# Squaring x's blocks as they land, and preparing the spatial weights within gate groups of a hybrid decoder layer

**Trace summary.** How to read it: one execution, slowest core, us unless ns; L and a number is a source line. 1 busy time by engine, 2 the same in 40 slices (tenths; PEclk the granted TensorE clock), 3 DMA queues, 4 the chain that set the end, 5 groups by cost and what they waited for, 6 DMA issues and landing times.

```text
span 553.1 us, 9080 instructions; the slowest of 8 cores (548.4 to 553.1 us)
## 1 busy us (share of the span) xinstructions
PE 489.0 (88%) x2906; PEld 236.2 (43%) x2954; DVE 280.2 (51%) x530; ACT 187.5 (34%) x538; POOL 134.2 (24%) x151
## 2 busy tenths in 40 slices
PE   0346799789999998999999999999999999999992
PEld 0333444334444466444444444444443444444442
DVE  1333315544101124655565766666768746855544
ACT  0555350012000015165652433455444543122122
POOL 5121500001000024001001110302002635577663
PEclk9956699989999999999999999999999999999998
DMA  8999999999999999999998885195999940654313
GB/s 225 226 261 205 161 157 157 157 170 164 166 164 155 164 130 145 162 153 157 155 162 111 110 117 80 12 143 111 170 153 235 171 155 20 247 190 152 153 78 153
DMA packets 55714, 85.13 MB, mean 154 GB/s; under 512 B 1482, under 2 KB 45666, under 8 KB 52468
## 3 DMA queue, kind: packets, MB, share of 16 engines
q0 software_dynamic: 49840, 55.61, 72.2%
q1 hardware_dynamic: 4500, 27.84, 14.3%
q10 hardware_dynamic: 1328, 1.09, 0.8%
HBM read 131.69 MB, written 8.45 MB: 253 GB/s over the span
## 4 chain that ended last, share of the span: by engine, by line
PE 60%; DMA 18%; DVE 8%; issue 6%; ACT 3%; POOL 2%; another core or an unknown queue 1%; DVEq 0%; ACTq 0%; POOLq 0%; SPq 0%
PE pp L972 58%; DMA ring<-w_in 7%; DMA vn<-w_ada 5%; DMA aT<-x 4%; DVE tnha L680 2%; DMA hTa<-ln_g 2%; PE pp L1100 1%; ACT atta L623 1%; DVE aT L677 1%; POOL hTa L508 1%; DVE pp L813 1%; POOL aT L482 1%; ACT tnha L642 1%; DVE sb_nmax L821 1%
## 5 line engine op out<-in xcount | busy, mean ns | idle before, releaser
L972 PE MATMUL pp<-hTa,ring 128*128 128x512 bf16 x747 | 170.9, 383 | 6.5 <-DVE hTa L677 2.4
L972 PEld LDWEIGHTS pp<-hTa,ring 128*128 128x128 bf16 x768 | 73.9, 99 | 97.3 <-issue 15.6
L972 PE MATMUL pp<-ring,aT 128*128 128x512 bf16 (+1 forms) x515 | 112.0, 372 | 2.9 <-DVE mrow L680 1.3
L972 PEld LDWEIGHTS pp<-ring,aT 128*128 128x128 bf16 x528 | 50.6, 98 | 59.7 <-issue 4.6
L614 ACT ACTIVATE atta<-atta,sb_rden 128x128 bf16<-128x128 bf16 x128 | 40.9, 390 | 92.7 <-DVE sb_rden L828 92.7
L972 PE MATMUL pp<-ring,hTa 128*128 128x512 bf16 x249 | 56.3, 379 | 0.7 <-issue 0.5
L623 ACT ACTIVATE atta<-pp,sb_nmax 128x129 bf16<-128x129 f32 x128 | 45.4, 369 | 30.7 <-DVE sb_nmax L821 30.7
L508 POOL TENSOR_TENSOR hTa<-hTa 128x512 f32<-128x512 f32 x31 | 51.2, 1670 | 13.9 <-DMA hTa<-x 9.0
L658 ACT ACTIVATE cacta<-hTa 128x512 bf16<-128x512 f32 (+1 forms) x32 | 20.0, 624 | 63.3 <-POOL hTa L508 62.9
L972 PEld LDWEIGHTS pp<-ring,hTa 128*128 128x128 bf16 x256 | 24.2, 98 | 30.6 <-issue 2.7
L380 POOL DMA_DIRECT2D ring<-w_ada x9 | 12.8, 1424 | 81.4 <-PE pp L972 81.0
(11 more groups left out here) (154 smaller groups left out, 533.1 us busy)
## 6 DMA issues: line engine op xcount, KB each, us to landing
ring<-w_ada POOLq DMA_DIRECT2D x9, 2048.0 KB, 41.6
ring<-w_in POOLq DMA_DIRECT2D x5, 2048.0 KB, 45.5
aT<-x SPq DMA_DIRECT2D x8, 1024.0 KB, 11.4
ring<-w_out POOLq DMA_DIRECT2D x4, 2048.0 KB, 29.2
hTa<-x SPq DMA_DIRECT2D x8, 1024.0 KB, 5.3
y<-hTa SPq DMA_DIRECT2D x7, 1024.0 KB, 4.3
vn<-w_ada POOLq DMA_DIRECT2D x3, 2048.0 KB, 54.1
ring<-w_in POOLq DMA_DIRECT2D x4, 1024.0 KB, 57.5
```

The lines of the kernel that those rows point to most:

```text
L972: return e.matmul(out, lhsT=lhs, rhs=rhs, start=start, stop=stop)
```

**Old kernel.**

| what | value |
|---|---|
| time, median of 2 runs | 555.05 us (554.09 to 556.02) |
| profiled execution, its own time | 554.68 us |
| its span on the slowest core (core 0) | 553.1 us |
| spans of all cores | 548.4 to 553.1 us |
| TensorE matmuls busy | 489.0 us, 88% of the span |
| VectorE, ScalarE, GpSimd busy | 280.2, 187.5, 134.2 us |
| mean granted TensorE clock, core 0 | 0.962 |
| bytes moved by DMA on core 0 | 85.13 MB, 154 GB/s on average |
| spatial weights' transfer | 512 KB, landed 31.3 us after its issue at 3.4 us |

**Reference program.**

```python
def chunked_spatial_gating(u, v, ln_g, ln_b, w_s, b_s):
    vn = layer_norm(v, ln_g, ln_b).reshape(B, nc, CHUNK, SGU_GROUPS, SGU_GROUP_DIM)
    w = w_s * causal[None]                      # 8 groups of 128 x 128, lower triangle
    mixed = jnp.einsum('gts,bnsgc->bntgc', w, vn) + b_s.T[None, None, :, :, None]
    return u * mixed.reshape(B, S, D_SGU)
...
mod = silu(c) @ w_ada + b_ada
shift, scale, gate = jnp.split(mod, 3, axis=-1)
h = rms_norm(x, norm_g) * (1.0 + scale[:, None, :]) + shift[:, None, :]
z = h @ w_in
q, k, v, g_attn, u, v_s, g_sgu = jnp.split(z, splits, axis=-1)
attn = sliding_window_sink_attention(q, k, v, sinks) * jax.nn.silu(g_attn)
sgu = chunked_spatial_gating(u, v_s, ln_g, ln_b, sgu_w, sgu_b) * jax.nn.silu(g_sgu)
x = x + gate[:, None, :] * (jnp.concatenate([attn, sgu], axis=-1) @ w_out)
return rms_norm(x, final_g)
```

**Change tried.** The small vectors are turned by TensorE behind block 1 of x, not ahead of block 0, and the tanh of c follows on ScalarE after its copy of block 1. ScalarE therefore waits for no vector ahead of its first square. The spatial weights leave the loop over x. They are loaded after the 13th modulation row, turned within group 21, summed within group 22, and combined with ln_b and sgu_b within group 25, each time in the pair of banks that the group does not fill, after step 7 of its 16. The causal mask is a multiplication on VectorE in place of a select on GpSimd. Wnat, Wtmp, bl and br share the memory of the gate rows in place of qT's and vn's.

```diff
+W_AT = {21: 0, 22: 1, 25: 2}
+W_KC = 7
...
+    Wnat = part(gate_a, 0, [8, 128], F32)
+    Wtmp = part(gate_a, 4096, [8, 128], F32)
+    bl = part(gate_a, 0, [1024], F32)
+    br = part(gate_a, 4096, [1024], F32)
...
@@ sync @@
-                    e.dma_start(out=br[1:2, :], in_=sb_d.unsqueeze(0)).then_inc(d_cst, 16)
-                    e.wait_ge(dve_su, 1)
-                    e.dma_start(out=bl[0:1, :], in_=lnb_d.unsqueeze(0)).then_inc(d_cst, 16)
...
+            e.wait_ge(pe_ada, 13)
+            e.dma_start(out=Wnat, in_=sw_d.rearrange("g t s -> t g s")).then_inc(d_w, 16)
+            e.wait_ge(dve_w, 2)
+            e.dma_start(out=bl[0:1, :], in_=lnb_d.unsqueeze(0)).then_inc(d_cst, 16)
+            e.wait_ge(pe_w, 2)
+            e.wait_ge(act_w, 1)
+            e.dma_start(out=br[1:2, :], in_=sb_d.unsqueeze(0)).then_inc(d_cst, 16)
@@ gpsimd @@
-                if b == 4:
-                    e.wait_ge(dve_su, 6)
-                    e.affine_select(out=Wtmp, in_=Wtmp, pattern=[[0, 8], [1, 128]], compare_op=ALU.is_ge, fill=0.0,
-                                    base=0, channel_multiplier=-1).then_inc(pool_su, 1)
@@ scalar @@
-            e.dma_start(out=Wnat, in_=sw_d.rearrange("g t s -> t g s")).then_inc(d_w, 16)
-            e.wait_ge(dve_su, 2)
-            e.activation(out=tT, in_=cT, func=AF.Tanh, scale=0.5).then_inc(act_su, 1)
...
-                if b == 5:
-                    e.wait_ge(pool_su, 16)
-                    copy(WT, Wtmp, 0.5).then_inc(act_su, 1)
-                if b == 6:
-                    mod_row(0, SC0 + 1, bank(6))
+                if b == 1:
+                    e.wait_ge(dve_su, 2)
+                    e.activation(out=tT, in_=cT, func=AF.Tanh, scale=0.5).then_inc(act_su, 1)
+            mod_row(0, SC0 + 1, bank(6))
             scale(0)
-            e.wait_ge(pe_su, 4)
-            copy(R.rearrange("p a b -> p (a b)"), pair(2), 0.5).then_inc(act_su, 1)
...
+                if g == 25:
+                    e.wait_ge(pe_w, 3)
+                    copy(R.rearrange("p a b -> p (a b)"), pair(1 - pr(g)), 0.5).then_inc(act_w, 1)
+                if g == 21:
+                    e.wait_ge(dve_w, 1)
+                    copy(WT, Wtmp, 0.5).then_inc(act_w, 1)
@@ vector @@
-                if b == 2:
-                    e.wait_ge(pe_su, 2)
-                    cp(Wtmp.rearrange("p a b -> p (a b)"), pair(2)).then_inc(dve_su, 1)
-                if b == 5:
-                    e.wait_ge(pe_su, 3)
-                    e.wait_ge(d_cst, 32)
-                    cp(br[0:1, :], pp[2][0:1, :]).then_inc(dve_su, 1)
...
+            def w_part(n, p):
+                if n == 0:
+                    e.wait_ge(pe_w, 1)
+                    tt(Wtmp, pp[p][:, :].rearrange("p (a b) -> p a b", a=8),
+                       mjc.unsqueeze(1).broadcast_to([128, 8, 128]), ALU.mult).then_inc(dve_w, 1)
+                    e.memset(bl[0:2, :], 1.0).then_inc(dve_w, 1)
+                if n == 1:
+                    e.wait_ge(pe_w, 2)
+                    e.wait_ge(act_w, 1)
+                    cp(br[0:1, :], pp[p][0:1, :]).then_inc(dve_w, 1)
@@ tensor @@
-            e.wait_ge(pool_su, 2)
-            e.wait_ge(d_c, 64)
-            col = 0
-            for src, k in ((c16, 16), (b48, 48), (ng16, 16), (lg8, 8)):
-                t = e.transpose(out=bank(7, col, col + k), in_=src, identity=identf[0:k, 0:k])
-                col += k
-            t.then_inc(pe_su, 1)
...
-                if b == 2:
-                    e.wait_ge(d_w, 16)
-                    for g in range(8):
-                        t = e.transpose(out=pp[2][:, sl(g)], in_=Wnat[:, g], identity=identf)
+                if b == 1:
+                    e.wait_ge(d_c, 64)
+                    col = 0
+                    for src, k in ((c16, 16), (b48, 48), (ng16, 16), (lg8, 8)):
+                        t = e.transpose(out=bank(7, col, col + k), in_=src, identity=identf[0:k, 0:k])
+                        col += k
                     t.then_inc(pe_su, 1)
-                if b == 5:
-                    e.wait_ge(pool_su, 16)
-                    for h in range(2):
-                        m = mm(bank(4 + h, 0, 512, p=(0, 1)), onec,
-                               Wtmp[:, 4 * h:4 * h + 4].rearrange("p a b -> p (a b)"), True, True)
-                    m.then_inc(pe_su, 1)
-                if b == 6:
-                    e.wait_ge(dve_su, 5)
-                    scale_row(0)
-                    e.wait_ge(dve_su, 7)
-                    for g in range(8):
-                        m = mm(pp[2][:, sl(g)], bl[0:2, sl(g)], br[0:2, sl(g)], True, True)
-                    m.then_inc(pe_su, 1)
+            e.wait_ge(dve_su, 4)
+            scale_row(0)
             scale_cols(0)
...
+            def w_part(n, p):
+
+                if n == 0:
+                    e.wait_ge(d_w, 16)
+                    for c in range(8):
+                        t = e.transpose(out=pp[p][:, sl(c)], in_=Wnat[:, c], identity=identf)
+                    t.then_inc(pe_w, 1)
+                if n == 1:
+                    for h in range(2):
+                        m = mm(bank(2 * p + h, 0, 512, p=(0, 1)), onec,
+                               Wtmp[:, 4 * h:4 * h + 4].rearrange("p a b -> p (a b)"), True, True)
+                    m.then_inc(pe_w, 1)
+                if n == 2:
+                    e.wait_ge(d_cst, 32)
+                    e.wait_ge(dve_w, 3)
+                    for c in range(8):
+                        m = mm(pp[p][:, sl(c)], bl[0:2, sl(c)], br[0:2, sl(c)], True, True)
+                    m.then_inc(pe_w, 1)
...
+                if g in W_AT and kc == W_KC:
+                    emptied(e, g - 1)
+                    w_part(W_AT[g], 1 - pr(g))
...
+                if g - 1 in W_AT:
+                    e.wait_ge(*((dve_w, 1), (dve_w, 3), (act_w, 2))[W_AT[g - 1]])
```

More of the change, by code:

```diff
@@ L139, in build_nc @@
     qT = part(qT_a, 0, [8, T], BF16)
-    Wnat = part(qT_a, 0, [8, 128], F32)
-    Wtmp = part(qT_a, 4096, [8, 128], F32)
     vn_a = arena("vn", 16384)
@@ L144, in build_nc @@
     sq = part(vn_a, 0, [D], BF16)
-    bl = part(vn_a, 4096, [1024], F32)
-    br = part(vn_a, 8192, [1024], F32)
     ring_a = arena("ring", 65536)
@@ L186, in build_nc @@
     kb = own("kb", [2], F32)
[L187 to L190, removed]
+    c16 = part(tnh_a, 0, [128], F32)[0:16]
+    b48 = part(tnh_a, 512, [128], F32)[0:48]
+    ng16 = part(tnh_a, 1024, [128], F32)[0:16]
+    lg8 = part(tnh_a, 1536, [128], F32)[0:8]
     cst = own("cst", [88], F32)
@@ L232, in sem @@
         return nc.alloc_semaphore(name)
-    d_c, d_cst, d_w, d_hp, d_gb, d_fg = sem("d_c"), sem("d_cst"), sem("d_w"), sem("d_hp"), sem("d_gb"), sem("d_fg")
+    d_c, d_cst, d_w, d_hp, d_gb, d_fg = sem("d_c"), sem("d_lnb_sgub"), sem("d_w"), sem("d_hp"), sem("d_gb"), sem("d_fg")
     d_h, dve_h9, act_hq, pool_hq = sem("d_halo"), sem("dve_halo"), sem("act_halosq"), sem("pool_halosq")
@@ L248, in build_nc @@
     dve_q, dve_k, dve_v, dve_ga, dve_gs, dve_u = sem("dve_q"), sem("dve_k"), sem("dve_v"), sem("dve_ga"), sem("dve_gs"), sem("dve_u")
+    pe_w, dve_w, act_w = sem("pe_w"), sem("dve_w"), sem("act_w")
     dve_hs, dve_cb, dve_us = sem("dve_shift"), sem("dve_corr"), sem("dve_ugate")
@@ L263, in build_nc @@
     tiles = [("sc0", 1, ()), ("q", 0, ()), ("sc1", 3, ()),
-             ("sc2", 1, ((pe_ada, 1),)), ("sc3", 5, ((act_sq, 8), (pe_su, 4))), ("u0", 4, XD),
+             ("sc2", 1, ((pe_ada, 1),)), ("sc3", 5, ((act_sq, 8),)), ("u0", 4, XD),
              ("u1", 3, ((pe_ada, 2),)), ("sh0", 1, ((pe_ada, 3),)), ("sh1", 5, ((pe_ada, 4),)),
@@ L683, in _ @@
             e.memset(shc, 0.0)
-            e.memset(bl, 1.0).then_inc(dve_su, 1)
-            e.wait_ge(pe_su, 1)
-            cp(cst, bank(7, 0, 88)).then_inc(dve_su, 1)
             e.wait_ge(pool_su, 2)
@@ L689, in _ @@
             cp(ident, identf).then_inc(dve_su, 1)
[L690 to L693, removed]
             def normal(b):
@@ L706, in _ @@
                 cp(hT[:, 8:16, sl(b + 1)], pair_bf(b % 2)[:, 8:16, :]).then_inc(dve_ev, 1)
+                if b == 1:
+                    e.wait_ge(pe_su, 1)
+                    cp(cst, bank(7, 0, 88)).then_inc(dve_su, 1)
                 if b == 2:
-                    e.wait_ge(pe_su, 2)
-                    cp(Wtmp.rearrange("p a b -> p (a b)"), pair(2)).then_inc(dve_su, 1)
-                if b == 5:
-                    e.wait_ge(pe_su, 3)
-                    e.wait_ge(d_cst, 32)
-                    cp(br[0:1, :], pp[2][0:1, :]).then_inc(dve_su, 1)
+                    e.wait_ge(act_su, 1)
+                    stt(cs, tT, 1.0, cT, ALU.add, ALU.mult).then_inc(dve_su, 1)
+                    e.wait_ge(dve_su, 3)
+                    cp(cact[:, :, 4], cs).then_inc(dve_su, 1)
             e.wait_ge(d_hp, 32)
@@ L857, in mix_add @@
                 if b == 0:
+                    e.wait_ge(act_w, 2)
                     e.wait_ge(d_gr[0], 32)
@@ L872, in _ @@
                 for k in steps(g, False):
```

(44 more changed lines are left out.)

**After the run.** Change in run time: +0.56%.

The kernel takes 558.99 us, against 555.65 us for the kernel before in the same runs: the ratio is 1.0056, with a 95% interval from 1.0039 to 1.0073, or 3.1 us slower. The profiled execution took 562.83 us. One of the executions, at 640 us, and some of those in the experiments ran with a low clock on a die; they are left out of all ratios and means. The slowest core of the profiled one spans 560.8 us, the other seven 553.8 to 556.4 us. The mean of the eight spans in this profile is 555.7 us, and was 550.7 in that of the kernel before.

What follows compares the result with a forecast made beforehand. The prediction took the opening 112 us as bound by transfers and the gate groups by TensorE. It summed 555.05 - 2.1 + 4.8 + 0.3 = 558.05 us, stated as 557.6 for possible tail slack, range 553 to 560.5.

Steps and rivals of the forecast that it cites:

- Cost of the moved work: In the gate groups on TensorE: weight sums 1.8, transposes 1.0 and outer products 2.0 us, together 4.8 us added.
- Wait for the borrowed banks: In the gate groups: the next group waits until VectorE or ScalarE empties the borrowed pair, mostly covered by matmuls; 0.3 us added.
- Gain of the opening: In the opening 112 us: 0.5 MB of spatial weights no longer ahead in the transfers, at 248 GB/s, saves 2.1 us.
- No credit for early squares: In the loop over x: squaring starts near 8 us, the loop ends some 6 us sooner, none credited to the end.
- The backlog: In the queue of later weights: about 3.4 MB stands ahead of scale tile and q's third quarter; sooner issue only queues longer.
- The strongest other way: In the opening: no such backlog, all 6 us of x's loop reach the second wave of weights; it ends at 552.05 us.
- slack in the tail: At the kernel's end: TensorE may find slack there, so the summed 558.05 us was stated as 557.6 us.

**Why the prediction was right, and where its terms were not.**

The forecast was 557.6 us with a range from 553 to 560.5; measured were 558.99. Direction, size and range held, in part by luck. Both sides of the sum were too small: the cost by 3.4 us (8.5 for 5.1) and the gain by 4.0 (6.1 for 2.1), and the errors cancelled.

**The main cause of the loss** is that preparing the spatial weights within the gate groups costs TensorE 8.5 us, in a stretch where it is busy all the time, and the opening gives back only 6.1. This table takes each kernel's profile, as the mean of its eight cores in us. Its first columns are the start of the turning of the last block of x, and the issue and the landing of the first weight tile that GpSimd's queue is given after the loop over x; the last column is the mean span less the start of the first attention scores.

| kernel | chip | last block of x turned | weight tile issued | it lands | halo turned | first scores | from there to the end |
|---|---|---|---|---|---|---|---|
| before | first | 58.0 | 55.9 | 90.8 | 160.4 | 228.4 | 322.4 |
| the change | first | 47.2 | 51.5 | 86.0 | 155.2 | 224.8 | 330.9 |
| only the vectors moved | second | 59.6 | 57.4 | 89.3 | 158.7 | 226.5 | 322.3 |
| only the spatial weights moved | second | 54.3 | 58.5 | 83.9 | 154.7 | 222.0 | 329.5 |
| the change, sum in group 24 | second | 46.6 | 50.8 | 84.2 | 153.2 | 220.9 | 326.8 |
| the change without the late work | second | 46.4 | 50.5 | 84.0 | 152.6 | 220.3 | 322.5 |
| the change, run again | third | 46.5 | 50.7 | 84.1 | 153.2 | 220.8 | 330.9 |
| sum in group 24, and 0.5 MB ahead unread | third | 50.6 | 54.8 | 89.4 | 157.7 | 225.8 | 328.3 |

On the second and the third chip the change and its variant with the sum in group 24 agree within 0.1 us up to the first scores, so the rows of these two chips are compared there; the first chip is slower.

The late half lengthens the last column from 322.4 to 330.9 us, in both profiles of the change. With the late work left out it is back at 322.5, and with nothing altered but the place of the sum it is 326.8. So about 4.3 us are the work itself and 4.1 us are its place.

**Cost of the moved work, predicted 4.8 us.** The transposes (1.1 us, estimated by halving what had run at half clock) and the outer products (2.0, taken as they were) were sized rightly. The sums were taken at 1.8 us, which is what they cost at full clock (1.9 us in group 24). In group 22 they took 2.3 to 3.6 us, since the clock fell to 0.50 on every core, during the wait ahead of them or soon after it. When the change was run again the clock fell on five cores of eight, and where it did not the sums took 1.88 us.

**Wait for the borrowed banks, predicted 0.3 us: this step failed.** The prediction looked at the group that follows, and whether half a group of matmuls covers the emptying for it. That held: it is not where TensorE stood. The wait came ahead of the moved work: the sum borrows the banks of the group before, which were still full, because ScalarE ran four exponentials and the new cast before that group's tanh. It was 2.8 us on every core, and with it or behind it the clock fell on all eight cores of the first profile and on five of the second. Moving the sum from group 22 to group 24 removed both; the kernel then took 0.9996 of the time of the one before, where the change took 1.0056 and, run again on another chip, 1.0040.

**Gain of the opening, predicted 2.1 us: too small.** With the late work left out, the kernel took 6.1 us less than the one before (ratio 0.9889, interval 0.9848 to 0.9929); that is what the opening gives. The step that failed priced the 0.5 MB of spatial weights at the 248 GB/s of the stretch. Put back ahead and read by nothing, these bytes let the first weight tile behind the loop land at 89.4 us in place of 84.2, moved the halo's transposes from 153.2 to 157.7 us and the first scores by 4.9 us. With only the vectors moved, where they also stand ahead, the tile lands at 89.3. That the loop over x ends later with them (50.6 us in place of 46.6) is not the cause: with only the spatial weights moved it ends later still, at 54.3, and the tile lands at 83.9. Why half a megabyte delays the tile by 5.2 us and not by 2.1 no run shows. The whole kernel took 6.7 us more; about 1.5 us of that arise after the first scores, and no run explains them either.

**No credit for early squares: right in its result and, but for a size, in its reason.** The prediction said that weights issued sooner only queue longer, since a backlog stands ahead of them. Moving only the vectors gave a ratio of 0.9995. With the spatial weights moved, early squares issue the first weight tile behind the loop 7.7 us sooner (50.8 us, not 58.5), and it lands at the same time (84.2 and 83.9). TensorE spends the time won on waits of 5.2 us for weight tiles (core 0) that did not exist before. The backlog was put too high. It was worked out as 3.4 MB; two scale tiles and two quarters of q, 6.3 MB, were issued at the start, and this is what GpSimd's queue had moved on core 0 of the kernel before by 57.06 us, when the third quarter of q was issued (packets, MB, share):

```profile
q0 software_dynamic: 3393, 3.96, 49.3%
```

So 2.3 MB of them were left. The prediction also did not look at another wait. With the spatial weights in the loop and the squares early, TensorE reaches their turning sooner and stands there 11.2 to 17.5 us until they land, though half the cores had this wait at 5 to 9 us before. It holds up the loop but hardly the end: with the same bytes ahead and no such wait the loop's last block is turned 9.0 us sooner, and the first scores come 0.7 us sooner.

**The strongest other way, 552.05 us,** wanted all of the loop's head start to reach the second wave of weights and the end. The third quarter of q did land 6.9 us sooner on the slowest cores, and 5.0 on the mean of all, more than the 2.1 forecast; by the table this is the bytes' doing and not the loop's. In the two profiles of the first chip the loop ended 10.7 us sooner, and 5.2 of these were left at the halo and 3.6 at the first scores.

In those two profiles the mean span grew by 5.0 us, more than the 3.1 us of the measured time. The profiled execution of the change was a long one: its mean span is 555.7 us, and that of the other eleven executions is 554.3, on the average. On the third chip the mean span grew by 2.3 us over all executions, and the measured time by 2.2 (ratio 1.0040). That fits a cost of 8.5 us less a gain of 6.1. The 0.45 us that the prediction took off for slack in the tail are borne out by no run.

**What to carry to other kernels.**

When work is put into a busy engine's stream and borrows a buffer, cost the wait ahead of it as well as the one behind it: who empties the borrowed buffer, and what stands before that on its queue. A place two groups later, with the same work, was worth the whole loss here. A small load that is issued early and needed late is not free where the opening is bound by transfers: it can cost more than its bytes. Where a queue is backlogged, issuing its next load sooner does not make it land sooner; compare landing times, not only issue times, before counting a head start. Two errors that cancel look like a good forecast: run the variant that leaves the costly half out before trusting the terms.

**What the runs showed of the hardware.**

- On core 0 one idle stretch of 2.8 us in an otherwise full stretch of TensorE was followed by about 2.6 us at a granted clock of 0.50 to 0.52 and 1.0 us at 0.57. The same four instructions took 3.56 us behind it and 1.88 us in the kernel that did not idle, so the clock cost 1.7 us on top of the 2.8. The same idle stretch lowered the clock on all eight cores of this profile, on five when the change was run again, and on two with only the spatial weights moved; on the others the four instructions took 1.88 us.
- Half a megabyte in a third queue during the first 33 us cost 4.1 us at the end of the loop over x and 5.2 us at the landing of the next weight tile, where its share at 248 GB/s would be 2.1.
- A weight tile issued at 50.8 us and one issued at 58.5 us, each behind the same loads in its queue, landed at 84.2 and 83.9 us.
- A float32 product of 512 columns took 0.94 us at full clock (1.88 us for two, each issued as two instructions), against 4.92 us for 22 bf16 products, 0.22 us each: a factor of 4.2. The Trainium skill, "FP8 and Floating Point Precision", section "TensorE Precision Notes", has true FP32 take four passes through the array, and the trace agrees.
